# First output stage of a two-layer block: splits ahead of the stage, two led chunks, a moved modulation product and a moved gate

**Trace summary.** One profiled execution on the slowest core, in us unless ns is written; L12 is line 12 of the kernel. 1 busy time (PEld: TensorE's weight loads), 2 busy tenths in 40 slices (PEclk: granted clock), 3 DMA queues, 4 the chain that ended last, 5 costly groups with the idle time before them and its releaser, 6 DMA issues. The chain is left out here.

```text
span 1577.2 us, 29312 instructions
## 1 busy us (share of the span) xinstructions
PE 1490.9 (95%) x12379; PEld 1262.5 (80%) x12379; DVE 705.7 (45%) x1159; ACT 641.6 (41%) x1030; POOL 410.9 (26%) x107
## 2 busy tenths in 40 slices
PE   5999999988998999998999999988899999999998
PEld 4888897777786878997879887877778888887886
DVE  5354137768754431114644426676535434334002
ACT  4311215765754421105744545532533443443112
POOL 1322221111121224222012432300241444434342
PEclk9999999999999999999999999999999999999999
DMA  9344462242241022227521431000120323231331
GB/s 373 133 161 154 167 189 68 68 108 58 77 161 54 1 107 80 81 69 227 142 105 47 160 107 54 1 17 4 71 93 22 116 103 106 80 106 54 133 106 54
DMA packets 34163, 158.35 MB, mean 100 GB/s; under 512 B 6904, under 2 KB 8440, under 8 KB 19584
## 3 DMA queue, kind: packets, MB, share of 16 engines
q1 hardware_dynamic: 33024, 156.46, 30.0%
q10 hardware_dynamic: 1024, 0.21, 0.1%
HBM read 133.58 MB, written 3.15 MB: 87 GB/s over the span
## 5 line engine op out<-in xcount | busy, mean ns | idle before, releaser
L225 PE MATMUL banks<-ffn_token_parts,ffu_weight_parts 128*128 128x512 f32 (+1 forms) x1056 | 229.6, 380 | 1.2 <-POOL ffu_weight_parts L203 0.9
L225 PEld LDWEIGHTS banks<-ffn_token_parts,ffu_weight_parts 128*128 128x128 f32 x1056 | 191.7, 188 | 39.0 <-POOL ffu_weight_parts L203 1.1
L203 POOL TENSOR_TENSOR even_weight_parts<-weight_chunk,even_weight_parts 128x2048 fp32r<-128x2048 f32 x15 | 70.3, 4685 | 307.8 <-ACT even_weight_parts L197 307.8
L203 POOL TENSOR_TENSOR ffu_weight_parts<-weight_chunk,ffu_weight_parts 128x2048 fp32r<-128x2048 f32 x22 | 101.6, 4619 | 157.3 <-ACT ffu_weight_parts L197 157.3
L225 PE MATMUL banks<-even_token_parts,even_weight_parts 128*128 128x512 f32 (+1 forms) x672 | 124.8, 345 | 0.0
L1008 PE MATMUL banks<-even_token_parts,even_weight_parts 128*128 128x512 f32 (+1 forms) x576 | 122.6, 348 | 0.0
L3336 PE MATMUL banks<-ffd_weight_parts,ffn_f_parts 128*128 128x512 f32 x528 | 120.1, 389 | 1.6 <-PEq L3237 1.6
L225 PEld LDWEIGHTS banks<-even_token_parts,even_weight_parts 128*128 128x128 f32 x672 | 103.5, 188 | 19.5 <-issue 3.8
L3336 PEld LDWEIGHTS banks<-ffd_weight_parts,ffn_f_parts 128*128 128x128 f32 x528 | 99.0, 188 | 22.5 <-issue 2.0
L225 PE MATMUL banks<-sec_token_parts,sec_weight_parts 128*128 128x512 f32 (+1 forms) x528 | 114.9, 374 | 0.3 <-PEq L300 0.3
L3314 DVE SCALAR_TENSOR_TENSOR ffn_conv<-banks,b_ffn_taps,ffn_conv 128x511 f32<-128x511 f32 (+1 forms) x88 | 61.8, 744 | 111.9 <-ACT ffn_conv L3286 108.8
(11 more groups left out here) (461 smaller groups left out, 2662.1 us busy)
## 6 DMA issues: line engine op xcount, KB each, us to landing
weight_chunk<-in_ffn_up SPq DMA_DIRECT2D x22, 1024.0 KB, 4.8
weight_chunk<-in_w_in_even SPq DMA_DIRECT2D x16, 1024.0 KB, 7.3
front_late<-in_w_mod SPq DMA_DIRECT2D x16, 1024.0 KB, 4.9
weight_chunk<-in_w_in SPq DMA_DIRECT2D x13, 1024.0 KB, 4.8
weight_chunk<-in_w_out SPq DMA_DIRECT2D x12, 1024.0 KB, 6.8
weight_chunk<-in_w_in_odd SPq DMA_DIRECT2D x12, 1024.0 KB, 5.0
weight_chunk<-in_ffn_down SPq DMA_DIRECT2D x11, 1024.0 KB, 4.8
front_w<-in_w_mod SPq DMA_DIRECT2D x8, 1024.0 KB, 23.2
```

The source lines that it names most:

```text
L203: (on or self.nc.gpsimd).tensor_tensor(parts[:, 1], self.env.raw[s][:], parts[:, 0].bitcast(F32), ALU.subtract).then_inc(self.lo_done, 1)
L225: m = self.nc.tensor.matmul(o, w, self.env.tok[:, tp, k, a:b], start=k == 0 and n == 0, stop=k == KD - 1 and n == len(PASSES) - 1)
```

**Starting point.**

| | before |
|---|---|
| time, median of 3 runs | 1578.9 us (1578.76 to 1581.31) |
| the profiled execution, its own time | 1578.94 us |
| its span in the profile | 1577.2 us |
| TensorE (PE) busy | 1490.9 us, 95% |
| VectorE (DVE) busy | 705.7 us, 45% |
| ScalarE (ACT) busy | 641.6 us, 41% |
| GpSimd (POOL) busy | 410.9 us, 26% |
| mean granted TensorE clock | 0.992 |

**Reference program.**

```python
def first_block(x, c, ctx, c_ctx, w_mod, b_mod, norm_pre, norm_post, w_in_even, lam_a,
              subln_a, conv_b, w_in_odd, rpb_c, w_out):
    ...
    for l in range(DEPTH):
        ...
        mod_x = (silu_c @ w_mod[l] + b_mod[l])[:, None, :]
        mod_c = (silu_cc @ w_mod[l] + b_mod[l])[None, None, :]
        sh_x, sc_x, g_x = jnp.split(mod_x, 3, axis=-1)
        sh_c, sc_c, g_c = jnp.split(mod_c, 3, axis=-1)
        hx = rms_norm(x, norm_pre[l]) * (1.0 + sc_x) + sh_x
        hc = rms_norm(ctx, norm_pre[l]) * (1.0 + sc_c) + sh_c
        w_in = w_in_even[j] if l % 2 == 0 else w_in_odd[j]
        px = hx @ w_in
        ...
        x = x + g_x * rms_norm(mx @ w_out[l], norm_post[l])
        if need_ctx:
            ctx = ctx + g_c * rms_norm(mc @ w_out[l], norm_post[l])
    return x

def second_block(...):
        ...
        f = (jax.nn.silu(gate) * val) @ ffn_w_down[l]
        h = h + _rms_norm(f, post_ffn_norm[l])
    return h
```

**Patch.** It makes four edits. In the mixer, ScalarE casts the second pair of output chunks and the first group's rows of two tiles (`EVEN_BEGUN` = 2), and VectorE makes these rows' remainders; `stage_out` then leaves those splits out, and VectorE makes the remainders of both chunks of the second pair. `stage_out` leads two chunks (four products) of the odd layer's projection where it led one, and `stage_odd_proj` starts after them. The last late modulation product and the columns made from it each stand one value tile later. In `stage_ffn_down` the last tile's total is multiplied by its gate before the root is there, and the root's factor is then applied together with the residual.

```diff
--- before.py
+++ after.py
@@ -293,7 +293,7 @@
     side = lambda i, h: h ^ (first_side if i < 2 else 0)
     half_chunk = lambda i, h: 2 * (side(i, h) ^ first_side)
     cols = lambda i: slice(jobs[i][2] * P, (jobs[i][2] + 1) * P)
-    groups = lambda i: 1 if i < split_tiles else 2
+    groups = lambda i: 0 if i < begun else 1 if i < split_tiles else 2
     splits = lambda i: sum(groups(j) for j in range(i))
     part = lambda p, i: env.tok[:, p, :, cols(i)]
     wide_column = lambda v: v.unsqueeze(2).to_broadcast([P, KD, P])
@@ -307,7 +307,8 @@
 
         @block.gpsimd
         def _(pool):
-            ring.lo(pool, 2, 0)
+            if not begun:
+                ring.lo(pool, 2, 0)
             for s in range(2):
                 next_ring.lo(pool, s, s)
 
@@ -346,9 +347,11 @@
 
             split(0)
             split(1)
-            ring.hi(act, 1, 0)
+            if not begun:
+                ring.hi(act, 1, 0)
             split(2)
-            ring.hi(act, 1, 1)
+            if not begun:
+                ring.hi(act, 1, 1)
             for i in range(3, tiles):
                 split(i)
             for i in range(0, tiles, 2):
@@ -380,7 +383,7 @@
                     pe.wait_ge(added, i - 1)
                 for step_k in range(FT if h == 0 and i < begun else 0, KD):
                     k = step_k if i >= split_tiles else (step_k + FT) % KD
-                    if i < split_tiles and step_k == FT:
+                    if begun <= i < split_tiles and step_k == FT:
                         pe.wait_ge(mix_lo, splits(i + 1))
                     if step_k == FT and turned_tile is not None:
                         turn(turned_tile)
@@ -409,7 +412,7 @@
                 for k in range(KD):
                     if (n, k) == (0, FT):
                         turn(tiles - 2)
-                    if (n, k) == (lead_chunks, 2):
+                    if (n, k) == (1 if begun else lead_chunks, 2):
                         turn(tiles - 1)
                     for i, (wp, tp) in enumerate(PASSES):
                         nc.tensor.matmul(
@@ -455,9 +458,12 @@
                 dve.wait_ge(hi_done, i + 1)
                 nc.vector.tensor_tensor(part(1, i), back(i), part(0, i).bitcast(F32), ALU.subtract).then_inc(lo_done, 1)
 
+            if begun:
+                for c in (2, 3):
+                    ring.lo(dve, c, c % 2, nc.vector)
             for i in range(tiles):
                 split(i)
-                if i == 1:
+                if i == 1 and not begun:
                     dve.wait_ge(ring.lo_done, 3)
                     ring.lo(dve, 3, 1, nc.vector)
             for i in range(0, tiles, 2):
@@ -609,7 +615,7 @@
         squared, mean_made, bias_made, o_mean, o_root, inverted, spread_ready, o_normed, mixed_hi, x_back = (
             sem("squared"), sem("mean_made"), sem("bias_made"), sem("o_mean"), sem("o_root"), sem("inverted"), sem("spread"), sem("o_normed"),
             sem("mixed_hi"), sem("x_back"))
-        mixed_lo = sem("mixed_lo")
+        mixed_lo, head_done = sem("mixed_lo"), sem("head_done")
         SMALL = 16 * 7
 
         streams = [(env.X, TX, 0, 0), (env.CX, TC, TX, 1)]
@@ -973,9 +979,9 @@
                     else:
                         pe.wait_ge(v_out, n - 1)
                     ring.natural(s, t, v_bank(n)).then_inc(v_ready, 1)
-                    if n == 0:
+                    if n == 1:
                         late_mod(MOD_LATE - 1)
-                    if n == 1:
+                    if n == 2:
                         pe.wait_ge(late_added, MOD_LATE)
                         pe.wait_ge(rope_done, 2 * FT)
                         mod_columns(env, 2, mod_row, range(12, 20)).then_inc(late_cols, 1)
@@ -1210,6 +1216,12 @@
                     act.wait_ge(x_out, n + 1)
                     act.wait_ge(c_copied, copies(n + 1))
                     gated(a, FT - 1 if a == 0 else FT)
+                act.wait_ge(c_ready, TILES - 2 - EARLY)
+                for s in range(2):
+                    out_ring.hi(act, 1, s)
+                act.wait_ge(head_done, FT)
+                for t in range(EVEN_BEGUN):
+                    split_hi(env, mix, 0, t, env.out_tok).then_inc(mixed_hi, 1)
 
             @block.vector
             def _(dve):
@@ -1442,7 +1454,7 @@
                     gate = pT[:, E_G * FT + f, :]
                     dve.wait_ge(silu_done, 2 if f < FT - 1 else 3)
                     dve.wait_ge(o_normed, f + 1)
-                    nc.vector.scalar_tensor_tensor(gate, OT[:, f, :], env.subln[:], gate, ALU.mult, ALU.mult).then_inc(step, 1)
+                    nc.vector.scalar_tensor_tensor(gate, OT[:, f, :], env.subln[:], gate, ALU.mult, ALU.mult).then_inc(head_done, 1)
 
                 dve.wait_ge(exp_done[0], UNITS)
                 dve.wait_ge(unit_step, us.n)
@@ -1463,6 +1475,10 @@
                 gate_row(1)
                 gate_row(2)
                 gate_head(FT - 1)
+                dve.wait_ge(head_done, FT)
+                for t in range(EVEN_BEGUN):
+                    dve.wait_ge(mixed_hi, EVEN_BEGUN + t + 1)
+                    split_lo(env, nc.vector, mix, 0, t, env.out_tok)
 
 
 def layer_even(env):
@@ -1488,7 +1504,7 @@
         norm = lambda r: (env.gain[:, 1, :, r], env.shift[:, 1, :, r])
         stage_out(
             env, "out0", [(env.X, TX, 0, env.gate[0], *norm(0)), (env.CX, TC, TX, env.gate[1], *norm(1))],
-            mix, out_ring, wide, env.ring, (1, S), 2 * NT - 2, pT[:, E_O * FT : (E_O + 1) * FT, :].rearrange("p f t -> p (f t)"), 1,
+            mix, out_ring, wide, env.ring, (2, S), 2 * NT - 2, pT[:, E_O * FT : (E_O + 1) * FT, :].rearrange("p f t -> p (f t)"), 1,
             EVEN_BEGUN, EVEN_BEGUN)
 
 
@@ -1542,14 +1558,10 @@
                 def tile(s, f, n, free, out, tokens):
                     if f == 0:
                         pe.wait_ge(ring.lo_done, n // 2 + 1)
-                    if free is not None:
-
-                        pe.wait_ge(x_out, free)
+                    pe.wait_ge(x_out, free)
                     ring.transposed(s, f, out, tokens).then_inc(tile_ready, 1)
 
-                pe.sem_inc(tile_ready, 2)
-                for j in (2, 3):
-                    tile(j // 2, j % 2, j, None, (x_bank(j),), ((0, S),))
+                pe.sem_inc(tile_ready, 4)
                 with pe.Fori(1, ONLY_X // 2) as i:
                     for j in range(4):
                         if j % 2 == 0:
@@ -3428,14 +3440,17 @@
                     st.link(nc.vector.scalar_tensor_tensor(Y[:, t % 2, :], total(t), s, gate, ALU.mult, ALU.mult))
                     nc.vector.tensor_tensor(env.X[:, t, :], env.X[:, t, :], Y[:, t % 2, :], ALU.add).then_inc(updated, 1)
                 s = ss[:, LAST, 1:2]
-                dve.wait_ge(squared, LAST + 1)
-                nc.vector.tensor_scalar(ss[:, LAST, 0:1], ss[:, LAST, 0:1], EPS, None, ALU.add).then_inc(mean_ready, 1)
+                dve.wait_ge(updated, LAST)
+                for h in range(2):
+                    dve.wait_ge(squared, LAST + h + 1)
+                    st.inc(nc.vector.tensor_tensor(Y[:, 1 - LAST % 2, cols(h)], bank(env, 2 * LAST + h), gate[:, cols(h)], ALU.mult))
+                    if h == 0:
+                        nc.vector.tensor_scalar(ss[:, LAST, 0:1], ss[:, LAST, 0:1], EPS, None, ALU.add).then_inc(mean_ready, 1)
                 dve.wait_ge(root_ready, TX)
                 st.link(nc.vector.reciprocal(s, s))
                 for h in range(2):
-                    x, y = env.X[:, LAST, cols(h)], Y[:, LAST % 2, cols(h)]
-                    st.link(nc.vector.scalar_tensor_tensor(y, bank(env, 2 * LAST + h), s, gate[:, cols(h)], ALU.mult, ALU.mult))
-                    nc.vector.tensor_tensor(x, x, y, ALU.add).then_inc(half_updated, 1)
+                    x, y = env.X[:, LAST, cols(h)], Y[:, 1 - LAST % 2, cols(h)]
+                    nc.vector.scalar_tensor_tensor(x, y, s, x, ALU.mult, ALU.add).then_inc(half_updated, 1)
 
 
 ROWS2 = ("dt_bias", "a_log", "ssd_d")
```

**Outcome.** Run time stayed within half a per cent, up by 0.23%.

| | before | after |
|---|---|---|
| time, median | 1578.43 us (20 runs) | 1581.84 us (20 runs) |
| ratio to before, 95% interval | | 1.0023 (1.0015 to 1.0032) |
| the profiled execution, its own time | 1578.94 us | 1577.4 us |
| its span | 1577.2 us | 1575.6 us |
| TensorE busy | 1490.9 us, 95% | 1486.4 us, 94% |

The change costs 0.23%, about 3.6 us by the ratio (the two medians lie 3.4 us apart). Single executions spread far more than that (1573.52 to 1583.08 us before, 1577.4 to 1584.33 us after), and the profiled one of after is the fastest of its 20. Beside the one of before it gained 2.6 us by 200 us, ahead of anything that the change touches, and 2.3 us between 1034 and 1218 us, in code that the change leaves alone. So the two spans are not to be subtracted: the traces are compared stretch by stretch.

A forecast was written before the change was run, and what follows sets the result against it. TensorE, 95% busy, was taken to bound the kernel. The terms -1.8 - 5.9 - 0.2 + 10.4 + 1.6 gave +4.1 us, set to +3.6: 1582.5 us, 8 times in 10 between 1579.3 and 1585.5.

The forecast's parts named there:

- the engines wait at the stage's end: Output stage's end: SyncE and ScalarE start the next stage's weights only once TensorE is through; basis of the +10.4 us.
- The way to a faster kernel that the prediction named: Stage's end: SyncE and ScalarE run ahead, third chunk fetched under led products, about 1569 us; faster by over 0.2%: 0.10.
- The wait's size: Behind the output stage: TensorE idle 0.6 + 11.87 = 12.5 us for the third chunk instead of 2.1, +10.4 us.
- The clock after the wait: Behind the wait at the next stage's start: the same low-clock loss as after the 2.95 us wait, +1.6 us.
- The gain at the start of the output stage: Output stage's start: shorter wait for split rows -1.35, no wait for weights -2.95, no low clock -1.6; together -5.9 us.
- The modulation product: Modulation product one tile later: its weights are there, so its 1.78 us wait goes, -1.8 us.
- The gate ahead of the root: Program's last rows: the gate moves ahead of the root, -0.2 us.
- the penalties: Two led chunks: +10.4 us of idle time and +1.6 us of clock loss, which may be a little less.

**Why the prediction was right.**

The prediction was 1582.5 us (1579.3 to 1585.5) where 1581.84 us were measured, with slower by over 0.2% as the likeliest outcome; the ratio is 1.0023 (1.0015 to 1.0032), so the loss is clear of zero but its lower end lies below 0.2%.

**The main cause.** The change makes the kernel slower because the second led chunk takes away the work that covered the next weights. A led chunk is a chunk of the next stage's weights whose two products TensorE already makes in the output stage. SyncE and ScalarE turn to the weights behind the led ones only when the output stage is over, that is behind TensorE's last led product, and GpSimd's split waits for ScalarE's cast. Before, two products, 11.17 us together, stood behind that boundary while the third chunk was fetched, cast and split; now they stand ahead of it, and TensorE waits 12.10 us where it had waited 1.29 + 0.84 us. Four runs show it; the kernel before took 1577.33 us beside them. With one led chunk put back in the changed kernel it took 1567.55 us, a ratio of 0.994 (0.9917 to 0.9963). With the two led chunks alone in the kernel before it took 1589.4 us, 1.0069 (1.0043 to 1.0096), at 12.19 us of waiting. With the fetch alone moved ahead of the boundary the wait fell to 7.15 us and the time to 1574.69 us, 0.9987 (0.9973 to 1.0001). With fetch, cast and split ahead of it the wait was 1.20 us and the time 1567.94 us, 0.9944 (0.9927 to 0.996), still with two led chunks. The stretch from the first led matmul to VectorE's copy of the third chunk's first tile says the same without the spread of whole executions: 33.83 us before, 45.63 us after, and in the four runs, in this order, 33.81, 46.48, 39.96 and 32.61 us. The page "DMA: Bandwidth & Descriptors" of the Trainium skill, under "Rules for kernel authors", tells one to issue a transfer early, compute, and wait for it late; the trace agrees, since the same fetch issued some 30 us earlier took 4.95 us off the wait.

**That the engines wait at the stage's end** was read rightly. It was read from SyncE's fetch going out 0.14 us after TensorE's first product behind the boundary although its buffer had long been free. After the change the fetch went out 0.59 us after the last led product, 24.9 us after the second raw buffer came free; and where the fetch was moved ahead, ScalarE's cast still began 0.52 us after the last led product, though no transfer was under way any more. The way to a faster kernel that the prediction named, about 1569 us if the third chunk were fetched under the led products, does not happen by itself; built on purpose, with cast and split as well, it took 1567.94 us.

**The wait's size** was forecast as 12.5 us in place of 2.1, so +10.4; it is 12.10, and the stretch from the first led matmul to the third chunk's first product grew by 9.69 us. The fetch took 4.89 us from issue to cast, a little less than before (5.16).

**The clock after the wait** was carried over from the 2.95 us wait of before as +1.6. It is +2.11: the granted clock was 0.61 over the first 6 us of matmuls, 17 of them in place of 26. The step was right, its size a little small, and that it came so near is in part luck: after 12.19 us of waiting, with the two led chunks alone, the clock was 0.50 over those 6 us and the same tile came 2.86 us late. The page "TensorE: Matmul & The Clock Gate" of the Trainium skill, under "HAM oscillation — how this bites in real kernels", says of a kernel that waits for each next slice of an operand that the wait throttles the array again, so that the next piece of work starts at the slow clock; the trace agrees, with 0.61 after this wait and 1.00 where only 1.20 us of it were left.

**The gain at the start of the output stage** was forecast as -5.9 (-1.35 of TensorE's 1.76 us wait for split rows, -2.95 for its wait for the weights' second half, -1.6 for the low clock after that wait) and is -6.0. The early splits end 0.2 us before the products that TensorE begins ahead of the stage do, so they cost nothing, and 0.45 us of the boundary is left, as assumed.

**The modulation product** behind one more value tile was forecast as -1.8 and gave -1.85. **The gate ahead of the root**, at the program's end, was forecast as -0.2 and gave -0.66 in the two traces: the second of the two multiplications by the gate overlaps with the root, and the two fused operations behind it take 1.41 us together where four took 2.87 us. This term was undersized; alone it is too small to be seen in the measured time. No run took these three gains apart: together they are shown by the run with one led chunk, 1567.55 us against 1577.33, and one by one they are read from one trace of each kernel.

The five stretches add up to +3.3 us, against a measured +3.6. What the traces do not separate is the rest, 0.3 us, which is less than the interval's half width. The forecast's terms added up to +4.1, and +3.6 was set because the penalties might be a little less, with no row for the half microsecond. That it lands on the measured +3.6 is luck in part: the wait came out 0.7 us smaller and the gate's gain 0.5 us larger than forecast, but the clock's loss 0.5 us larger; and the time before, 1578.9 us where the forecast was made, is 1578.43 us over 20 runs.

**What to carry to other kernels.**

Work that is moved ahead of a boundary is lost as cover for what starts behind it: before leading more products, look at which engine's chain begins at the boundary, and put that chain's length (here 0.6 us to the fetch's issue, 4.9 for the fetch, 1.9 for the cast and 4.6 for the split) against what TensorE still has to do there. Move the chain with the work. And when single executions spread by several microseconds, compare two traces by stretches between the same instructions, not by their spans.

**What was not expected of the hardware.**

The low clock after a wait does not simply grow with the wait. Over the 6 us behind 2.95 us of idle time, in the kernel before, the granted clock was 0.73, with 20 matmuls:

```profile
486.50:492.50 6.00, 5.95 (x20) 4.78 (x21) 4.79 (x9) 0.14 (x2) 0.00 (x0) 0.73 0.76 303
```

With the fetch alone moved ahead it was 0.74 after 7.15 us, again with 20 matmuls. After the change it was 0.61 after 12.10 us (17 matmuls), and with the two led chunks alone 0.50 after 12.19 us (14 matmuls), where 26 run at 1.00. So a wait more than twice as long cost the clock no more, and two waits of nearly the same length left room for 17 and for 14 matmuls. Each figure is one execution, and what sets the length of the slow stretch is not shown here. Waits of 1.20 and 1.29 us left the clock at 1.00. A mean of 0.50 is the lower level, 1.2 GHz, throughout. A mean between 0.50 and 1.00 is here a stretch that began at 1.2 and ended at 2.4 GHz: behind the wait of 12.10 us the means of successive 2 us were 0.50, 0.50, 0.84 and 1.00.
